# Retention scan one block ahead, pooling weights asked for earlier, and two pooling products inside the last retention block

## The edit

- The backward scan and its copy to Sbf run for one block in each of the first three blocks, always the next block's; before, the first block did block 3 and the second did blocks 2 and 1.
- mixr is one tensor for each block, at the place in Ust that its own tiles held; `finish` waits for that block's copy and for the scan that still reads it.
- The decayed queries of the forward direction (`decays(i, 0)`) come before the masked scores on VectorE, those of the backward direction behind them; TensorE's state products wait for each direction by itself.
- Wu and Wout_p are loaded into the two rotary-table buffers (at 62720 and 58624), each once the last rotation that reads that buffer is through; bands and WplT go to 0, where Wq was, once the last queries are made.
- The first two pairs of the pooling input are made before the last block's scores, in banks 6 and 7, and the next two, in 4 and 5, behind its products.

```diff
@@ -224,7 +224,7 @@
     gs = own("gs", [128, 2, 512], F32, 77056)
     l1 = own("l1", [128, 2, 512], F32, 81152)
     l2 = own("l2", [128, 2, 512], F32, 85248)
-    mixr = own("mixr", [128, 2, T], BF16, 89344)
+    mixr = [own("mixr", [128, 2, n], BF16, 89344 + 4 * t0) for t0, n in BLK]
     n_sq = own("sq", [128, 8, 512], BF16, 0)
@@ -234,12 +234,12 @@
     wadaP = own("wada", [128, 8, 1024], BF16, 67584)
-    Wu = own("Wu", [128, 8, 256], BF16, 0)
-    Wout_p = own("Wout_p", [128, 2, 1024], BF16, 4096)
+    Wu = own("Wu", [128, 8, 256], BF16, 62720)
+    Wout_p = own("Wout_p", [128, 2, 1024], BF16, 58624)
     Wout_r = own("Wout_r", [128, 2, 1024], BF16, 8192)
-    bands = own("bands", [128, 20, 128], BF16, 58624)
-    WplT = own("WplT", [128, 2, 64], F32, 63744)
-    Wps = own("Wps", [128, 2, 64], BF16, 64256)
+    bands = own("bands", [128, 20, 128], BF16, 0)
+    WplT = own("WplT", [128, 2, 64], F32, 5120)
+    Wps = own("Wps", [128, 2, 64], BF16, 5632)
     utok = own("utok", [128, NT, 256], BF16, 16896)
     Wc = own("Wc", [128, 2, 1024], BF16, 53248)
     pooledT = [own("pooledT", [128, T], BF16, (26112, 12288)[i]) for i in range(2)]
@@ -861,17 +861,18 @@
                     q0, p = (h % 2) * 64, h // 2
                     pe.matmul(bank(2 + p, q0, q0 + 64, c * 128, c * 128 + 128), vbt[:, tb, h * 64:(h + 1) * 64],
                               SD[c // 2][:, h % 2, c % 2, p, :], start=c == 0, stop=False)
-            pe.wait_ge(*o_dve.at(l, "qb", bi))
-            pe.wait_ge(*k_act.at(l, "sb", bi))
             pe.wait_ge(*sf_copied.at(l, NT - 1))
-            for c, tb in enumerate(tiles_of(bi)):
-                for h in range(4):
-                    q0, p = (h % 2) * 64, h // 2
-                    inter = [(d_, s) for d_, s in ((0, tb - 1 if tb else None), (1, slot_b(tb))) if s is not None]
-                    for d_, s in inter:
+            for d_ in range(2):
+                pe.wait_ge(*o_dve.at(l, "qb", bi, d_))
+                if d_:
+                    pe.wait_ge(*k_act.at(l, "sb", bi))
+                for c, tb in enumerate(tiles_of(bi)):
+                    s = slot_b(tb) if d_ else tb - 1 if tb else None
+                    for h in range(4) if s is not None else ():
+                        q0, p = (h % 2) * 64, h // 2
                         ins = pe.matmul(bank(2 + p, q0, q0 + 64, c * 128, c * 128 + 128), Sbf[q0:q0 + 64, s, d_, p, :],
-                                        qd[d_][q0:q0 + 64, p, c * 128:(c + 1) * 128],
-                                        start=False, stop=d_ == inter[-1][0] and tb == tiles_of(bi)[-1])
+                                        qd[d_][q0:q0 + 64, p, c * 128:(c + 1) * 128], start=False,
+                                        stop=d_ == 1 and tb == [t for t in tiles_of(bi) if slot_b(t) is not None][-1])
             ins.then_inc(*o_pe.tick(l, "o", bi))
         pe_queries(pe, l, 0, 1)
@@ -881,19 +882,21 @@
                 squares(i - 1)
             if i + 1 < len(order):
                 pe_queries(pe, l, i + 1, 1)
+            else:
+                pe.wait_ge(*wu_in.at(l))
+                pe.wait_ge(*o_dve.at(l, "t", order[-1], 1))
+                pe_u(pe, l, 0)
+                pe_u(pe, l, 1)
             scores(i)
             gate(i)
             products(i)
             if i + 1 < len(order):
                 pe_queries(pe, l, i + 1, 0)
-        pe.wait_ge(*wu_in.at(l))
-        for i in range(len(upairs(l))):
+        for i in range(2, len(upairs(l))):
             if i == 4:
                 squares(len(order) - 1)
-            if i in (0, 1):
-                pe.wait_ge(*o_dve.at(l, "SD", order[-1], 0, i))
-            elif i in (2, 3):
-                pe.wait_ge(*o_dve.at(l, "t", order[-1], 1))
+            if i < 4:
+                pe.wait_ge(*o_dve.at(l, "SD", order[-1], 0, i - 2))
             pe_u(pe, l, i)
     def both(t, n):
@@ -922,9 +925,6 @@
             n = BLK[bi][1]
             if i:
                 gate(i - 1)
-            if i == 1:
-                act_back(act, l, 2)
-                act_back(act, l, 1)
             act.wait_ge(*o_pe.at(l, "o", bi))
             if i:
                 act.wait_ge(*o_pe.at(l, "ss", order[i - 1]))
@@ -933,8 +933,8 @@
             act.activation(out=both(l1, n), in_=both(gs, n), func=AF.Exp, scale=-1.0).then_inc(*o_act.tick(l, "e", bi))
             act.wait_ge(*o_act.at(l, "e", bi))
             act.activation(out=both(l1, n), in_=both(l1, n), func=AF.Ln, bias=epsb[:, 2:3]).then_inc(*o_act.tick(l, "l1", bi))
-            if i == 0:
-                act_back(act, l, 3)
+            if i + 1 < len(order) and order[i + 1]:
+                act_back(act, l, order[i + 1])
         for i in range(4):
             act_u(act, l, i)
         gate(len(order) - 1)
@@ -952,19 +952,18 @@
                 dve.wait_ge(*o_pe.at(l, "s", order[i - 2], len(tiles_of(order[i - 2])) // 2 - 1))
             dve_rope(dve, o_dve, l, "q", bi, p, QB[p][0], qr[i % 2][:, p, 0:n], "qr")
-        def decays(i):
+        def decays(i, d_):
             bi = order[i]
             nt = len(tiles_of(bi))
             if i:
                 dve.wait_ge(*o_pe.at(l, "o", order[i - 1]))
             for p in range(2):
                 dve.wait_ge(*(o_dve.at(l, "qr", bi, p) if bi else o_dve.at(l, "t", bi, p)))
-            for d_ in range(2):
-                for p in range(2):
-                    ins = dve.tensor_tensor(out=qd[d_][:, p, 0:nt * 128].rearrange("p (c i) -> p c i", c=nt),
-                                            in0=qr[i % 2][:, p, 0:nt * 128].rearrange("p (c i) -> p c i", c=nt),
-                                            in1=bc(tabQ[:, d_, p, :], 1, [128, nt, 128]), op=ALU.mult)
-            ins.then_inc(*o_dve.tick(l, "qb", bi))
+            for p in range(2):
+                ins = dve.tensor_tensor(out=qd[d_][:, p, 0:nt * 128].rearrange("p (c i) -> p c i", c=nt),
+                                        in0=qr[i % 2][:, p, 0:nt * 128].rearrange("p (c i) -> p c i", c=nt),
+                                        in1=bc(tabQ[:, d_, p, :], 1, [128, nt, 128]), op=ALU.mult)
+            ins.then_inc(*o_dve.tick(l, "qb", bi, d_))
         def gate(i):
             bi = order[i]
@@ -977,8 +976,7 @@
             bi = order[i]
             n = BLK[bi][1]
             dve.wait_ge(*o_act.at(l, "r", bi))
-            t0 = BLK[bi][0]
-            dve.tensor_tensor(out=mixr[:, :, t0:t0 + n], in0=both(gs, n), in1=both(l2, n),
+            dve.tensor_tensor(out=mixr[bi][:, :, :], in0=both(gs, n), in1=both(l2, n),
                               op=ALU.mult).then_inc(*o_dve.tick(l, "y", bi))
         queries(0, 0)
@@ -992,6 +990,7 @@
             if i:
                 queries(i, 0)
                 gate(i - 1)
+            decays(i, 0)
             for g in range(len(tiles_of(bi)) // 2):
                 dve.wait_ge(*o_pe.at(l, "s", bi, g))
                 if g == 0 and i:
@@ -1001,12 +1000,13 @@
                                       in0=bank((SB0, SB1)[g][par], 0, 128, 0, 512).rearrange("p (c q i) -> p c q i", c=2, q=2),
                                       in1=bc(Mtab[:, par, :, :], 1, [128, 2, 2, 128]),
                                       op=ALU.mult).then_inc(*o_dve.tick(l, "SD", bi, g, par))
-            decays(i)
-            for back in ((3,), (2, 1))[i] if i < 2 else ():
-                dve_scan_back(dve, l, back)
-            if i == 1:
-                dve.wait_ge(*k_act.at(l, "sb", 1))
+            decays(i, 1)
+            if i + 1 < len(order) and order[i + 1]:
+                dve_scan_back(dve, l, order[i + 1])
             if i:
+                dve.wait_ge(*k_act.at(l, "sb", order[i - 1]))
+                if bi:
+                    dve.wait_ge(*k_dve.at(l, "sb", tiles_of(bi)[-1], 1))
                 finish(i - 1)
                 dve.wait_ge(*o_dve.at(l, "y", order[i - 1]))
             dve.wait_ge(*o_pe.at(l, "g", bi))
@@ -1025,14 +1025,15 @@
     def pool_pool(pool, l):
         last = outs(l)[-1]
+        pool.wait_ge(*o_dve.at(l, "t", 2, 0))
+        pool.dma_start(out=Wu[:, :, :], in_=w_in_d[l].rearrange("(k p) n -> p k n", p=128)[:, :, 1440:1696]
+                       ).then_inc(*wu_in.tick(l))
         pool.wait_ge(*o_dve.at(l, "t", 1, 0))
+        pool.dma_start(out=Wout_p[:, :, :], in_=w_out_d[l, 768:1024, :].rearrange("(k p) n -> p k n", p=128)
+                       ).then_inc(*woutp_in.tick(l))
+        pool.wait_ge(*o_pe.at(l, "q", last, 0))
         pool.dma_start(out=bands[:, :, :], in_=bands_d.rearrange("p (a i) -> p a i", a=20)).then_inc(*bands_in.tick(l))
         pool.dma_start(out=WplT[:, :, :], in_=w_pool_d[l].rearrange("p (a c) -> p a c", a=2)).then_inc(*wpl_in.tick(l))
-        pool.wait_ge(*o_pe.at(l, "q", last, 0))
-        pool.dma_start(out=Wu[:, :, :], in_=w_in_d[l].rearrange("(k p) n -> p k n", p=128)[:, :, 1440:1696]
-                       ).then_inc(*wu_in.tick(l))
```

(11 more changed lines are left out.)

## The computation

```python
def ret_states(k, v, log_g, s0):
    ...
    def step(s, u_c):
        return g_chunk * s + u_c, s
    s_fin, s_start = lax.scan(step, s0, u)          # states at the chunk starts
    ...

def retention_bidir(q, k, v, lg, s0_f, s0_b):
    st_f, fin_f = ret_states(k, v, lg[0], s0_f)
    ...
    st_b, fin_b = ret_states(kb, vb, lg[1], s0_b)   # on flipped tokens
    o = ret_outputs(q, k, v, lg[0], st_f, True) + flip(ret_outputs(qb, kb, vb, lg[1], st_b, False))
    return o, fin_f, fin_b

def retention_out(o, g):
    ...
    return jax.nn.silu(g) * head_norm(o).reshape(B, L, RET_W).astype(g.dtype)

def token_mix(...):
    rq_l, rk_l, rv_l, rg_l, cq_l, ckv_l, kpe_l, u_l = split_proj(hx @ w_in)
    ...
    pool_l = pool_branch(u_l, w_pool, pool_scale)
    out_l = jnp.concatenate([ret_l, mla_l, pool_l], axis=-1) @ w_out
```

## Baseline

| | before |
|---|---|
| time, median of 3 (lowest to highest) | 2429.96 us (2429.18 to 2434.68) |
| profiled execution: its own time | 2427.66 us |
| span of its slowest core (all: 2413.7 to 2426.1) | 2426.1 us |
| busy: TensorE, VectorE, ScalarE | 2135.9, 1458.5, 1105.8 us (88%, 60%, 46%) |
| mean granted TensorE clock, slowest core | 0.948 |
| chain that ended last, by engine | PE 76%, DVE 9%, ACT 6%, issue 4%, DMA 4% |

### Its profile

The page is one execution under the profiler, slowest core; times in us unless marked ns, Lnnn a source line. Parts: engine busy times, 40 slices in busy tenths (PEclk is TensorE's granted clock), DMA queues, the critical chain, the costliest instruction groups (busy, mean ns, idle before and its releaser), DMA issues.

```text
span 2426.1 us, 35344 instructions; the slowest of 8 cores (2413.7 to 2426.1 us)
## 1 busy us (share of the span) xinstructions
PE 2135.9 (88%) x11518; PEld 984.1 (41%) x11518; DVE 1458.5 (60%) x2036; ACT 1105.8 (46%) x1387; POOL 79.5 (3%) x123
## 2 busy tenths in 40 slices
PE   0786987999996999999996869899999789999995
PEld 0343542333333455555542435333333234444442
DVE  1676547666555666666665675555564565666665
ACT  2633144988986211111154232578899631111122
POOL 0010000000000000000000010000000000000000
PEclk9898996999998999999998989999999899999997
DMA  9322870000206244446020024200020402322002
GB/s 202 101 45 39 118 141 16 14 5 4 36 1 104 36 61 63 61 65 100 19 27 16 18 38 75 55 18 10 5 40 1 70 0 44 53 45 35 1 35 104
DMA packets 82157, 116.65 MB, mean 48 GB/s; under 512 B 5792, under 2 KB 42272, under 8 KB 81984
## 3 DMA queue, kind: packets, MB, share of 16 engines
q0 software_dynamic: 57536, 74.32, 20.8%
q1 hardware_dynamic: 24448, 40.08, 5.8%
HBM read 175.60 MB, written 8.39 MB: 76 GB/s over the span
## 4 chain that ended last, share of the span: by engine, by line
PE 76%; DVE 9%; ACT 6%; issue 4%; DMA 4%; DVEq 0%; ACTq 0%; POOL 0%; POOLq 0%; SPq 0%
PE ps L1731 20%; PE ps L1751 17%; PE ps L1453 11%; PE ps L1466 10%; DMA wada<-w_ada 3%; PE ps L1113 3%; DVE tmpf L1706 2%; PE ps L808 2%; PE ps L1209 2%; PE psT L1647 2%; ACT H L1683 2%; PE ps L596 2%; ACT PT L1502 1%; PE ps L1486 1%; ACT sq L1661 1%
## 5 line engine op out<-in xcount | busy, mean ns | idle before, releaser
L1502 ACT ACTIVATE PT<-ps 128x1024 bf16<-128x1024 f32 (+1 forms) x584 | 559.9, 1015 | 90.8 <-PE ps L1453 88.6
L1751 PE MATMUL ps<-h,W 128*128 128x512 bf16 (+1 forms) x2304 | 497.9, 374 | 43.8 <-DVE X L341 43.8
L341 DVE SCALAR_TENSOR_TENSOR X<-ps,modT,X 128x512 f32<-128x512 f32 (+1 forms) x688 | 474.2, 718 | 62.1 <-PE ps L1486 16.9
L1731 PE MATMUL ps<-H,W 128*128 128x512 bf16 (+1 forms) x2304 | 494.0, 373 | 18.4 <-ACT H L1683 18.4
L1769 ACT ACTIVATE rl<-ps 128x512 f32<-128x512 f32 (+1 forms) x288 | 164.6, 573 | 694.6 <-PE ps L1731 688.5
L1798 DVE TENSOR_TENSOR h<-rl 128x512 bf16<-128x512 f32 (+1 forms) x288 | 190.2, 663 | 331.9 <-ACT rl L1769 331.9
L1466 PE MATMUL ps<-PT,vaug 128*128 128x512 bf16 (+1 forms) x1168 | 349.5, 380 | 8.8 <-DVE mixm L1561 7.9
L1453 PE MATMUL ps<-qTh,kTm 96*128 96x512 bf16 (+1 forms) x1168 | 350.3, 382 | 2.4 <-ACT PT L1502 1.6
L1751 PEld LDWEIGHTS ps<-h,W 128*128 128x128 bf16 x2304 | 227.6, 99 | 299.0 <-issue 62.9
L1556 DVE RECIPROCAL rden<-ps 64x512 f32<-64x512 f32 (+1 forms) x72 | 228.8, 3177 | 185.3 <-PE ps L1466 184.4
L1731 PEld LDWEIGHTS ps<-H,W 128*128 128x128 bf16 x2304 | 228.2, 99 | 273.6 <-issue 39.2
(11 more groups left out here) (194 smaller groups left out, 1581.1 us busy)
## 6 DMA issues: line engine op xcount, KB each, us to landing
W<-w_ff POOLq DMA_DIRECT2D x32, 1024.0 KB, 15.7
wada<-w_ada POOLq DMA_DIRECT2D x12, 2048.0 KB, 29.9
X<-xT SPq DMA_DIRECT2D x4, 2048.0 KB, 24.8
rq<-ropeM SPq DMA_DIRECT2D x16, 512.0 KB, 4.7
outT<-ost SPq DMA_DIRECT2D x32, 256.0 KB, 2.1
rope<-ropeR SPq DMA_DIRECT2D x12, 512.0 KB, 4.5
kTm<-kpe SPq DMA_DIRECT2D x16, 144.0 KB, 3.0
Wvf<-w_in_ext SPq DMA_DIRECT2D x2, 1024.0 KB, 8.3
```

The costliest lines, as they stand in the source:

```text
L341: return dve.scalar_tensor_tensor(out=xblk(oc, bi), in0=bank(b, 0, 128, 0, n), scalar=mod(l, gvi, oc, int(bi == 0)), in1=xblk(oc, bi), op0 ...
L1502: act.activation(out=PT[c % 3][:, :].rearrange("p (a i) -> p a i", a=2)[:, :, 0:n], in_=ps2[c % 2][:, :].rearrange("p (a i) -> p a i", a=2 ...
L1731: ins = pe.matmul(bank(u % 6, 0, 128, 0, n), W1[g % 3][:, c, f * 128:(f + 1) * 128], H[:, c, t0:t0 + n], start=c == 0, stop=c == 7)
L1751: ins = pe.matmul(bank(u % 6, 0, 128, 0, n), W2[g % 3][:, f, oc * 128:(oc + 1) * 128], h1[(k - 1) % 2][:, f, 0:n], start=f == 0, stop=f == 3)
```

## Measured

The edit saved 0.76% of the run time.

The changed kernel takes 2412.75 us (median of 4; the highest of them, 2557.59, was a disturbed run and is not in the ratio) against 2429.61: the ratio is 0.9924, 95% interval 0.9906 to 0.9941, so about 18.5 us faster, where 2409 was forecast within 2400 to 2419. The profiled execution's slowest core went from a span of 2426.1 to 2409.2 us.

A forecast was written before the change was run, and what follows sets the result against it. No engine was taken to be at its limit: retention loops between VectorE and TensorE, then TensorE waits for Wu. Some 15 us in layer 1 and 8 in layer 0, less 2 for clock and contention, gave 2409 us, range 2400 to 2419.

The forecast's parts named there:

- Wait for Wu in layer 1: End of layer 1's retention: about 7 us of pure waiting for Wu's transfer goes, and 2.3 us of slow products behind it.
- Two pairs inside the last block: Layer 1: two pooling input pairs, 1.76 us each, move into the last block's idle TensorE time; counted as 2.5 us.
- The same pairs in layer 0: Layer 0: two pairs no longer stand before the last squares, so wada's load comes 3.5 us earlier.
- The loop: Retention blocks between VectorE and TensorE: earlier decays and a scan of 8 steps moved later together save about 3.5 us a layer.
- 0.89 us wait: VectorE's wait for ScalarE's copy in the second block, expected to go along with the scan moved to the third.
- clock and contention: A deduction of 2 us from the whole forecast gain.
- The decays in VectorE's idle time: First half of the decays fills an idle 1.00 us of VectorE ahead of the score products: about 1 us in three blocks.
- Layer 0 ends on the load of wada: End of layer 0's retention: wada comes earlier by Wu's wait (1.5), two pairs (3.5) and the loop: 8 us.
- Layer 1 in sum: Layer 1's terms together: 7 + 2.3 + 2.5 + 3.5, some 15 us.
- The way to a loss: Wu lands late and scores behind its products wait, holding the last block 7 us in both layers: 2437 us; slower 0.04.

The follow-up runs named there:

- The loop's part alone: Kernel before plus mixr by block, scan spread and forward decays ahead of the masked scores; loads and pairs as before, pairs in the change's banks: 0.9981, 2425.56 us.

## Afterwards

### Why the prediction was right, and which terms were mis-sized

The direction and the range were right: about 20.6 us were forecast, 18.5 measured. **The largest cause is that the pooling weights Wu are asked for a block earlier**: with the early loads alone the kernel took 0.9962 of its time, about 9.2 us of the 18.5. The loop's part alone gave 0.9981 (4.6 us), the two together 0.9942 (14.1 us), and the two pairs inside the last block the rest, 4.4 us. The parts add up, each known to some 3 us.

TensorE's timeline of layer 1 in the kernel before, slowest core, on which the readings below rest (idle time in brackets):

```profile
1417.02 6.41 PE L808 MATMUL ps<-H,WqA 128*128 128x512 bf16 x16 [5.32 <-DVE gs L1013]
...
1435.40 3.61 PE L808 MATMUL ps<-H,WqA 128*128 128x512 bf16 x16 [1.23 <-DVE gs L1013]
...
1455.80 7.57 PE L1050 MATMUL ps<-Wu,H 128*128 128x256 bf16 x48 [7.08 <-DMA Wu<-w_in_ext]
```

A stage is the time from a layer's first query product to its first output projection product.

- *Wait for Wu in layer 1, 7 us, and 2.3 us of slow products behind it: right for the core that counts.* On the core read, TensorE idled 7.08 us for the transfer. But that was the slowest core; over the eight cores TensorE idled 1.3 to 7.1 us between the last block and the pooling products. The gain of the mean core is therefore smaller (layer 1's stage with the loads alone: 107.9 to 102.0 us), and with it the cores come closer: spans were 2413.7 to 2426.1 before, 2402.5 to 2409.2 after. The time is that of the slowest core, so the forecast could be made from it.
- *Two pairs inside the last block, 2.5 us in layer 1: too small.* Putting them back behind the block cost 3.5 us of stage, since the idle 2.34 us that they fill is otherwise followed by gate products at 4.85 us in place of 3.63.
- *The same pairs in layer 0, 3.5 us: this term failed.* It measured 1.0. The last block has 256 tokens there and leaves no gap to fill; the granted clock was 0.50 while the first of them ran, and they took 3.62 and 2.21 us in place of 1.91 each, the scores behind them came late, and VectorE waited 2.65 us for them. What they spared was the same slow stretch on the gate products, 1.92 us with the pairs and 2.60 to 3.58 without. A pair put ahead of the scores is free only while VectorE is late by as much.
- *The loop, 3.5 us a layer: too large in sum, and wrong by layer.* The loop alone gave 4.6 us in layer 0 and 0.6 in layer 1. In layer 1 the blocks did get shorter (first gate product to last state product: 59.5 to 57.0 us in the mean core), but the stretch ahead of them, from the first query product to the first gate product, grew from 19.1 to 22.3 us, though the programs are the same there; the forecast has no term for it. Within the blocks, moving 8 scan steps from the second block to the third shortened one gap of TensorE and lengthened another: from 5.32 and 1.23 us to 2.91 and 2.98. Behind a gap of 1.23 us the 16 query products took 3.61 us, behind 2.98 they took 6.54, and behind 5.32 they took 6.41. Two middling gaps cost two slow stretches where one long gap cost one. With the old scan order put back the change took 0.9918 of the time before, the same as with the spread scan (0.9924): the spread scan gave nothing that can be measured in the time, and layer 1's stage was 4.4 us shorter without it. The forecast counted it as a gain together with a 0.89 us wait, and only took 2 us off in all for clock and contention.
- *The decays in VectorE's idle time, 1 us a block: the mechanism was right, and the loop's gain rests on it.* With them put back alone the kernel took 0.9958 in place of 0.9924, some 8 us and more than the loop gave in all. Every gap of TensorE behind a block of layer 1 grew by 0.4 to 0.7 us, slow queries followed each of them (5.30, 4.91, 5.30 us for 16 products), and in each block the state products waited another 0.3 to 0.4 us.
- *Layer 0 ends on the load of wada, 8 us earlier: about right, by partly cancelling errors.* The stage shortened by 6.9 us in the mean core: 4.6 by the loop (3.5 forecast), 1.3 by the loads on top of it (117.7 to 116.4 us; 1.5 forecast) and 1.0 by the pairs (3.5 forecast). Without the loop the loads gave nothing there (122.3 to 123.4).
- *Layer 1 in sum, 15 us: too large.* On the core read the stage fell from 110.6 us to the 99.2 that every core then took, 11.4 us, and by 8.7 in the mean core; the loop's term is most of what is missing. That the total still came near owes something to luck: layer 0 came out about right on cancelling errors, and 2 us had been taken off without a row for them.
- *The way to a loss (Wu lands late, and the scores wait with its products): did not come.* Asked for at 1414.17, Wu took 6.2 us and was wanted at 1431.46.

The clock: the granted clock of the changed kernel's queries in layer 1 was 1.00, 0.68 and 0.54 in three stretches, 2.4 GHz in the first and a mixture with 1.2 in the others, after TensorE had idled 1.28, 2.91 and 2.98 us. The Trainium skill, page "TensorE: Matmul & The Clock Gate", section "HAM oscillation — how this bites in real kernels", describes a kernel whose waits between groups of products make the clock fall again each time. The trace agrees for the second and third stretch, with VectorE in place of a transfer as what is waited for, and not for the first.

Left open: with the old scan order layer 1's stage is 4.4 us shorter than with the spread scan, yet the time differs by less than its interval. About 2.2 us of this lie in the gaps behind the blocks and the queries that follow them (22.5 against 20.3 us), and 2.2 ahead of the first gate product, where the two programs are the same. From the first query product to there it was 22.1 to 22.4 us on every core of the four kernels with the spread scan, and 18.5 to 20.4 on every core of the three with the old order, the kernel before among them. The part of it that is seen in the trace is query products at a lower granted clock (0.68 behind 1.96 us of idling in the changed kernel, 1.00 behind 1.61 with the old order, slowest core of each); no run tells why they fall so in one kernel and not in the other.

### What to carry to other kernels

A weight load that sits behind a buffer's last reader can be moved to another buffer, where there is one that is free earlier; the trace prices it as the idle time before its first product, and in a program on several cores the slowest core's wait is the one that counts. When work moves off one block of a loop onto another, add up the gaps of TensorE together with the products behind them: here two gaps of 2.9 us, each followed by slow products, cost no less than one of 5.4. Independent work filled into a gap is worth the gap and the slow stretch behind it, as long as nobody waits for what now stands behind it: the same two pairs were worth 3.5 us in layer 1 and 1.0 in layer 0.

### What the runs showed of the hardware

The length of the slow stretch did not grow with the gap ahead of it: 16 query products took 6.54 us (granted clock 0.54) behind 2.98 us of idling and 4.97 (0.71) behind 5.42. Nor does a short gap always leave the clock alone: in layer 0 of the kernel before, a gap of 1.23 us was followed by the same 16 products in 5.23 us (0.68), in layer 1 by 3.61 (1.00). And the wait for one transfer differed from core to core by 5.8 us (1.3 to 7.1) in one execution of one program, where after the change the same stage took 99.2 to 99.3 us on all eight.
